# A two-layer encoder trunk on eight cores: where the pooling scale is built, which queue loads x, how many output buffers there are, and the order at the conv's and the kernel's end

## The chip, the cores and the metric

One Trainium2 chip, 8 cores, the same program on each: every core gets 2048 rows of the long prompt (with 32 rows of halo ahead of them) and 256 rows of running streams. Nothing is exchanged between the cores. The metric is the time of one execution in microseconds on the slowest core.

## The reference, cut to what matters

```python
def rmsnorm(x, g):
    xf = x.astype(jnp.float32)
    y = xf * lax.rsqrt(jnp.mean(xf * xf, axis=-1, keepdims=True) + EPS)
    return (y * g.astype(jnp.float32)).astype(x.dtype)

# pool_mixer: per group of 256 channels, mean of the last w rows (w = 2, 4, 8, 16) minus the row
out = jnp.einsum('blgc,gcd->blgd', d, w_pool).reshape(bsz, L, D_MODEL)
return out * pool_scale, u[:, N - POOL_STATE:]

# conv_mixer
b, c, v = jnp.split(h @ w_conv_in, 3, axis=-1)
u = c * v
y = conv_w[0] * uf[:, 0:L] + conv_w[1] * uf[:, 1:1 + L] + conv_w[2] * uf[:, 2:2 + L]
return (b * y) @ w_conv_out, uf[:, -(CONV_WIDTH - 1):]

# trunk
for i in range(2):
    h = rmsnorm(x, norm_mix[i])
    x = x + (pool_mixer(h) if i % 2 == 0 else conv_mixer(h))
    x = x + sqrelu_mlp(rmsnorm(x, norm_mlp[i]), w_up[i], w_down[i])   # relu(h @ w_up)**2 @ w_down
return rmsnorm(x, norm_final), new_pool, new_conv
```

D_MODEL is 1024 and the inner width of the MLP 4096.

## The kernel before, in words

**Tiles.** A core's rows are 18 tiles of 128 rows (0 to 15 the prompt, 16 and 17 the running streams) and one tile of 32 halo rows, number 18. The residual x stays in SBUF as float32 (`X`), the normalised and transposed rows as bf16 (`hT`). The weights are cut into 20 chunks: 8 of the first MLP, 4 of the conv, 8 of the second MLP. A chunk is 8 pieces of 512 KB, 4 (conv: 6) for the first product and the rest for the second. A piece comes by DMA (L1137) as float32, and GpSimd casts it to bf16 into one of two weight buffers `W` (L1093, L1096, L1102); the first eight pieces are staged in tiles 8 to 15 of `X`, so tile t of these can be loaded only once piece t - 8 is cast.

**Steps.** The work is a list of steps that `plan` writes once. Each step has a part on some engines:

- `xload`: the DMA of a tile of x, issued by ScalarE (L823).
- `pool_h`: ScalarE takes the row's mean square and its inverse root (L800, L803, L807), VectorE scales the row into bf16 `h` (L911).
- `pool_weights`: VectorE multiplies the pooling weights `wpf` by the scale `psb`, which a DMA brings as 128 x 1024 (L936); `pool_weights_s` is the same for the streams' tiles (L927).
- `pool_band`: TensorE multiplies h of a tile and of the tile before by a banded matrix (L668, L670); VectorE and ScalarE each copy one half out of PSUM (L946, L837). `pool_mix`: TensorE multiplies by the pooling weights (L689), VectorE adds to `X` (L955).
- `norm` and `turn`: ScalarE's sums, GpSimd's scaling (L1058), and a transposition, by TensorE (L702) for the first norm of an MLP and by DMA (L1147) for later ones.
- `up` and `down`: the MLP's two products (L714, L726) with relu on ScalarE (L850), the square on VectorE (L969) and the addition to `X` on VectorE (L988). `cin` and `cout` are the conv's two products (L762, L773), with ScalarE and VectorE working through L867, L1005, L876, L1010, L1013 and L1018 between them; `conv_state_out` transposes the conv's new state (L790).
- `final`: ScalarE's sums, then the scaling by VectorE (L1038) or, for six of the odd tiles, by GpSimd in two instructions (L1069, L1073) into one of two buffers `yo`, and a DMA to `y` (L1164). Final number k waits until the DMA of final k - 2 has landed.

**Order.** Each engine goes through its own steps in the list's order, except that for the first steps strings of letters in `FIRST` set each engine's order by hand (`lanes`). PSUM is used as a ring of 8 banks in TensorE's order: step k on TensorE waits until what is in the bank from step k - 8 has been taken out.

```python
            elif kind == "final" and not final_on_pool(s[1]):
                ...
                if k >= 2:
                    e.wait_ge(out_y[k % 2], 16 * (k // 2))
                e.wait_ge(act_rf, k + 1)
```

**The start.** SyncE issues the bands, the norm's columns, the scale `psb`, the pooling weights in two halves and the identity, waits until the second half has landed (L1132), and goes on with the weight pieces. ScalarE issues tiles 18, 0, 1 and 2 of x, then does tile 18's sums, issues 3 to 6, and so on. VectorE's first step after two memsets is `pool_weights(0)`.

## Time and profile before

| what | us |
|---|---|
| median of 3 runs | 1344.96 |
| lowest and highest run | 1344.35, 1428.33 |
| the profiled execution, its own time | 1344.32 |
| its span on the slowest core (5) | 1342.7 |
| spans of the 8 cores | 1339.2 to 1342.7 |
| TensorE busy | 1301.2 |
| VectorE, ScalarE, GpSimd busy | 844.6, 392.3, 297.6 |

The span runs from the first to the last instruction of the core. A row of the timeline gives start, duration, engine, line, operation, output and input, a count if several are merged, and in brackets the engine's idle time just ahead of it with what ended it. PE is TensorE, DVE VectorE, ACT ScalarE, POOL GpSimd, SP SyncE; a q behind the name is the engine's own queue of commands.

### The profile page before, as it was taken

What the parts mean: (1) busy time and instruction counts of PE and PEld (TensorE: products, weight loads), DVE (VectorE), ACT (ScalarE), POOL (GpSimd) and SP (SyncE); (2) the same over time, 40 slices, a digit from 0 to 9 for tenths busy, and PEclk for the clock granted to TensorE, in tenths of its full rate; (3) what the DMA queues carried; (4) which work ended last, traced back from release to release, by engine and by line L of the source; (5) the groups of instructions that cost most, each with busy time, mean ns of one, the idle gap of its engine ahead of it and who ended that gap; (6) DMA issues with size and microseconds to landing.
All of it is one profiled execution on the core that took longest, in us unless ns stands there. A gap on an engine that the chain in (4) does not pass through costs nothing.

```text
span 1342.7 us, 24646 instructions; the slowest of 8 cores (1339.2 to 1342.7 us)
## 1 busy us (share of the span) xinstructions
PE 1301.2 (97%) x7248; PEld 667.4 (50%) x7248; DVE 844.6 (63%) x1381; ACT 392.3 (29%) x881; POOL 297.6 (22%) x369
## 2 busy tenths in 40 slices
PE   3999999999999999999999998999999999999996
PEld 2666654445454545444454544444444444444563
DVE  5888555555555555568777777555555555555676
ACT  5773311111111113552222236311111111111164
POOL 1531131202020203343212115320202021111033
PEclk9999999999999999999999999999999999999998
DMA  8850052313040302453312127630404040311024
GB/s 255 247 159 7 11 168 95 95 32 124 4 126 1 126 1 79 99 119 101 125 32 95 48 48 137 163 99 28 126 0 126 1 126 32 94 53 43 1 116 167
DMA packets 68348, 117.88 MB, mean 88 GB/s; under 512 B 41913, under 2 KB 42169, under 8 KB 68226
## 3 DMA queue, kind: packets, MB, share of 16 engines
...
q14 instruction: 53, 0.43, 0.1%
...
## 4 chain that ended last, share of the span: by engine, by line
PE 95%; ACT 1%; DVE 1%; DMA 1%; issue 1%; SPq 0%; DVEq 0%; ACTq 0%
PE ps L714 37%; PE ps L726 37%; PE ps L762 13%; PE ps L773 4%; PE ps L689 1%; DMA wpf<-w_pool 1%; ACT junk L800 1%; PE ps L668 1%; PE ps L702 1%; DVE X L988 0%; PE ps L737 0%; ACT sd L803 0%; DVE yo L1038 0%; DMA y<-yo 0%; DVE h L911 0%
## 5 line engine op out<-in xcount | busy, mean ns | idle before, releaser
L714 PE MATMUL ps<-hT,W 128*128 128x512 bf16 (+2 forms) x2816 | 550.6, 341 | 0.6
L726 PE MATMUL ps<-W,aT 128*128 128x512 bf16 x2304 | 548.3, 379 | 1.6 <-DVE aT L969 1.5
L988 DVE TENSOR_TENSOR X<-ps,X 128x512 f32<-128x512 f32 x720 | 466.0, 683 | 11.8 <-PE ps L726 11.4
L969 DVE TENSOR_TENSOR aT<-ps,r 128x512 bf16<-128x512 f32 (+2 forms) x352 | 207.9, 594 | 382.6 <-ACT r L850 372.2
L714 PEld LDWEIGHTS ps<-hT,W 128*128 128x128 bf16 x2816 | 274.6, 98 | 242.2 <-issue 1.3
L850 ACT ACTIVATE r<-ps 128x512 f32<-128x512 f32 (+2 forms) x352 | 181.5, 519 | 726.2 <-PE ps L714 682.2
L726 PEld LDWEIGHTS ps<-W,aT 128*128 128x128 bf16 x2304 | 224.2, 98 | 253.0 <-issue 3.1
L1093 POOL TENSOR_SCALAR W<-stage,gcolsb 128x512 bf16<-128x512 f32 x120 | 82.7, 704 | 507.7 <-PE ps L714 409.2
L762 PE MATMUL ps<-hT,W 128*128 128x512 bf16 (+2 forms) x960 | 193.4, 358 | 0.1
L762 PEld LDWEIGHTS ps<-hT,W 128*128 128x128 bf16 x960 | 93.5, 98 | 95.2 <-issue 1.6
L1058 POOL TENSOR_SCALAR hb<-X,rs 128x1024 bf16<-128x1024 f32 (+1 forms) x56 | 62.8, 1124 | 176.6 <-ACT rs L807 150.0
L800 ACT ACTIVATE junk<-X 128x1024 bf16<-128x1024 f32 (+2 forms) x93 | 97.4, 1048 | 12.5 <-DMA X<-xin 4.6
L1096 POOL TENSOR_SCALAR W<-stage 128x1024 bf16<-128x1024 f32 x60 | 62.5, 1043 | 119.2 <-DMA stage<-wst 64.6
L1102 POOL TENSOR_SCALAR W<-stage,gcolsb 128x256 bf16<-128x256 f32 x96 | 49.3, 532 | 124.0 <-PE ps L762 52.3
L773 PE MATMUL ps<-W,gT 128*128 128x512 bf16 x288 | 70.2, 383 | 3.7 <-DVE gT L1018 3.7
L1010 DVE SCALAR_TENSOR_TENSOR yb<-u,cwb,yb 128x512 f32<-128x512 f32 (+1 forms) x40 | 30.1, 752 | 37.8 <-ACT yb L876 37.8
L876 ACT ACTIVATE yb<-u,cwb 128x512 f32<-128x512 f32 (+1 forms) x40 | 27.2, 680 | 79.1 <-DVE u L1005 79.1
L773 PEld LDWEIGHTS ps<-W,gT 128*128 128x128 bf16 x288 | 28.0, 98 | 36.6 <-issue 6.0
L1005 DVE TENSOR_TENSOR u<-ps,v_sb 128x512 f32<-128x512 f32 (+1 forms) x40 | 25.3, 633 | 13.5 <-ACT v_sb L867 5.4
L668 PE MATMUL ps<-bandsb,h 128*128 128x128 bf16 x128 | 14.2, 224 | 20.2 <-DVE h L911 20.0
L867 ACT COPY v_sb<-ps 128x512 f32<-128x512 f32 (+1 forms) x40 | 21.7, 543 | 34.0 <-PE ps L762 33.2
L1013 DVE SCALAR_TENSOR_TENSOR yb<-u,cwb,yb 128x512 f32<-128x512 f32 (+1 forms) x40 | 28.6, 714 | 4.5 <-DVE yb L1010 0.5
...
## 6 DMA issues: line engine op xcount, KB each, us to landing
stage<-wst SPq DMA_DIRECT2D x152, 512.0 KB, 4.2
...
hT<-hb SPq DMA_TRANSPOSE x37, 3.2
...
```

The source lines that it names most:

```text
L714: mm = e.matmul(bank(kp)[:, 0:n], w_up_of(ci % 2)[:, d, fb * 128:(fb + 1) * 128], hT[:, d, c0:c0 + n], start=d == 0, stop=d == 7)
L726: mm = e.matmul(bank(kp)[0:R, :], aT[it % 2][:, fb, off:off + R], w_down_of(ci % 2)[:, fb, dh * 512:(dh + 1) * 512], start=fb == 0, stop=f ...
L762: mm = e.matmul(bank(kp + x)[:, 0:n], w_cin_of(ci % 2)[:, sec, d, jj * 128:(jj + 1) * 128], hT[:, d, c0:c0 + n], start=d == 0, stop=d == 7)
L773: mm = e.matmul(bank(kp), gT[it % 2][:, jj, off:off + 128], w_cout_of(ci % 2)[:, jj, dh * 512:(dh + 1) * 512], start=jj == 0, stop=jj == 1)
L800: e.activation(out=junk[0:rows, :], in_=X[0:rows, t, :], func=AF.Square, accum_out=ss[0:rows, col:col + 1]).then_inc(act_st, 1)
L850: e.activation(out=r_sb[kr % 2][:, 0:n], in_=bank(kp)[:, 0:n], func=AF.Relu).then_inc(act_relu, 1)
L969: e.tensor_tensor(out=aT[it % 2][:, fb, 0:n], in0=bank(kp)[:, 0:n], in1=r_sb[kr % 2][:, 0:n], op=ALU.mult).then_inc(dve_ps, 1)
L988: e.tensor_tensor(out=x, in0=bank(kp)[0:R, :], in1=x, op=ALU.add).then_inc(dve_ps, 1)
L1058: e.tensor_scalar(out=hb[b][0:R, :], in0=X[0:R, t, :], scalar1=rs[0:R, col:col + 1], scalar2=1.0, op0=ALU.mult, op1=ALU.mult).then_inc(poo ...
L1093: op = e.tensor_scalar(out=w_up_of(ci % 2)[:, 2 * piece + a, :], in0=st[:, a * 512:(a + 1) * 512], scalar1=gcols[:, c:c + 1], scalar2=1.0, ...
L1096: op = e.tensor_scalar(out=w_down_of(ci % 2)[:, piece - 4, :], in0=st, scalar1=1.0, scalar2=1.0, op0=ALU.mult, op1=ALU.mult)
L1102: op = e.tensor_scalar(out=w_cin_of(ci % 2)[:, sec, 4 * half + a, :], in0=st[:, a * 256:(a + 1) * 256], scalar1=gcols[:, c:c + 1], scalar2 ...
```

## The change

1. The scale comes as one row of 1024 numbers (`psrow`, 4 KB). A new step `pool_scale` has TensorE multiply a column of ones by it, in two float32 matmuls of 1 x 128 by 1 x 512, and ScalarE copies the two banks to `psb`.
2. All tiles of x are loaded from SyncE's queue, among the other first loads, in an order of their own.
3. h of tiles 18 and 0 to 5 is scaled on GpSimd. VectorE keeps the other tiles.
4. `yo` has six buffers. The four new ones lie where the conv's buffers are, and wait for the conv's end.
5. `FIRST` has new strings for the start, on SyncE also with the loads of x, and further strings for the steps around the end of the conv and at the end of the kernel.

```diff
-    xloads(HALO, 0, 1)
+    xloads(HALO)
+    seq.append(("first_loads", 0))
+    seq.append(("pool_scale",))
+    xloads(0)
+    seq.append(("first_loads", 1))
+    xloads(1)
+    seq.extend([("first_loads", 2), ("first_loads", 3)])
...
+def h_on_pool(t):
+    return t in (18,0,1,2,3,4,5)
...
 FIRST = {
-    "pe": [
-        "bbbbmmmmbbbbbmmmmmbbbbbmmmbbbmmbttmtmmuutuuuuuuttmdddddddbuubbbuummmdddddtuutumuuuuubdbbdddttbbbbbmm",
+    "pe": {
+        0: ["bqbbbbbmmmmmmbbbmbbbmmtttmmmtuuuuuubuubbbbbmmmmmmddddtddtddbbuuuuumtttuuuddddddbbbbbbmmmbbmmuuuu",
...
+        731: ["ggcggccgggggggguuuujgggdddgugggugu"],
+        1184: ["udddduuuuudduudddddduuuuuuuddd"],
+    },
...
     def program_pe(e):
...
+            if kind == "pool_scale":
+                e.wait_ge(in_psrow, 16)
+                e.wait_ge(dve_set, 1)
+                for half in range(2):
+                    mm = e.matmul(bank(kp + half), ones, psrow[:, half * 512:(half + 1) * 512], start=True, stop=True)
+                    mm.then_inc(pe_ps, 1)
...
     def program_act(e):
...
-            if kind == "xload":
-                t = s[1]
...
-                e.dma_start(out=X[0:rows, t, :], in_=xin[XROW[t]:XROW[t] + rows, :]).then_inc(in_x[t], 16)
+            if kind == "pool_scale":
+                for half in range(2):
+                    e.wait_ge(pe_ps, kp + half + 1)
+                    e.copy(out=psb[:, half * 512:(half + 1) * 512], in_=bank(kp + half)).then_inc(act_ps, 1)
...
     def program_dve(e):
...
-                if k >= 2:
-                    e.wait_ge(out_y[k % 2], 16 * (k // 2))
+                wait_yo(e, k)
                 e.wait_ge(act_rf, k + 1)
...
     def program_pool(e):
...
+            if kind == "pool_h":
+                t = s[1]
+                rows = 32 if t == HALO else 128
+                e.wait_ge(act_r0, due("r0", s))
+                if t >= 4 and t != HALO:
+                    for half in range(2):
+                        e.wait_ge(pe_ps, due("pe", ("pool_band", t - 3, half)))
+                e.tensor_scalar(out=h0_of(t)[0:rows, :], in0=X[0:rows, t, :], scalar1=rs[0:rows, t:t + 1],
+                                scalar2=1.0, op0=ALU.mult, op1=ALU.mult).then_inc(pool_h0, 1)
...
     def program_sp(e):
-        e.dma_start(out=bands[:, 0:OFF_MAINS], in_=bands_d[:, 0:OFF_MAINS]).then_inc(in_bands, 16)
-        e.dma_start(out=gcols, in_=gcols_d).then_inc(in_gcols, 16)
-        e.dma_start(out=psb, in_=psb_d).then_inc(in_wpool[0], 16)
...
+            if kind == "xload":
+                t = s[1]
+                rows = 32 if t == HALO else 128
+                if 8 <= t < 16:
+                    e.wait_ge(pool_w, t - 7)
...
+def wait_yo(e, k):
+    if k >= NYO:
+        e.wait_ge(out_y[k % NYO], 16 * (k // NYO))
+    elif k >= 2:
+        e.wait_ge(pe_ps, chunk_all[11])
+        e.wait_ge(dve_ps, due("dv", cins[-1], 2))
+        e.wait_ge(act_u, C.total["uu"])
```

ScalarE at the start of the program, before (`junk` is the output of a tile's sums, the 32x1024 one is the halo tile's):

```order
L823 DMA X<-xin 32x1024
L823 DMA X<-xin 128x1024 x3
L828 ACTIVATE sd<-epsb 128x1
L800 ACTIVATE junk,ss<-X 32x1024
L803 ACTIVATE sd<-ss,epsb 32x1
L807 ACTIVATE rs<-sd 32x1
L823 DMA X<-xin 128x1024 x4
L800 ACTIVATE junk,ss<-X 128x1024
```

The same stretch of ScalarE after the change, up to tile 2's sums (`X<-ps` is the scale's copy to `psb`, `dTs` are the copies of the first two tiles' bands):

```order
L881 ACTIVATE sd<-epsb 128x1
L860 ACTIVATE junk,ss<-X 32x1024
...
L860 ACTIVATE junk,ss<-X 128x1024
L863 ACTIVATE sd<-ss,epsb 128x1
L867 ACTIVATE rs<-sd 128x1
L876 COPY X<-ps 128x512 x2
L890 CAST dTs_75<-ps 128x512
L890 CAST dTs_76<-ps 128x512
L860 ACTIVATE junk,ss<-X 128x1024
```

No DMA is left on ScalarE; the scale's two copies stand between tile 1's sums and the copies of the first bands, and tile 2's sums come behind all of them.

TensorE at the conv's end, before (`W_46` with `gT` is cout, `W_46` with `hT` cin, `W_45` with `hT` up of the next chunk; L790 is the state):

```order
L762 MATMUL ps<-hT,W_46 128x512 x24
L773 MATMUL ps<-W_46,gT_85 128x512 x8
L714 MATMUL ps<-hT,W_45 128x256 x8
L773 MATMUL ps<-W_46,gT_86 128x512 x4
L714 MATMUL ps<-hT,W_45 128x256 x8
L773 MATMUL ps<-W_46,gT_86 128x512 x4
```

and after:

```order
L822 MATMUL ps<-hT,W_46 128x512 x48
L833 MATMUL ps<-W_46,gT_85 128x512 x16
L774 MATMUL ps<-hT,W_45 128x256 x32
L850 MATMUL ps<-identfb,nconvT 10x128 x8
L833 MATMUL ps<-W_46,gT_86 128x512 x6
```

The last two cins stand side by side, and eight couts of the group before, four ups and the state now come between the last cin and the first cout that reads its `gT_86`; before, four couts and one up did.

VectorE at the kernel's end, before (`yo` is a final, `X<-ps,X` an addition to the residual):

```order
L988 TENSOR_TENSOR X<-ps,X 128x512
L1038 SCALAR_TENSOR_TENSOR yo_87<-X,rs,gfinb 128x1024
L1038 SCALAR_TENSOR_TENSOR yo_88<-X,rs,gfinb 128x1024
L988 TENSOR_TENSOR X<-ps,X 128x512 x4
L1038 SCALAR_TENSOR_TENSOR yo_87<-X,rs,gfinb 128x1024
L1038 SCALAR_TENSOR_TENSOR yo_88<-X,rs,gfinb 128x1024
```

and after:

```order
L1043 TENSOR_TENSOR X<-ps,X 128x512 x4
L1092 SCALAR_TENSOR_TENSOR yo_89<-X,rs,gfinb 128x1024
L1043 TENSOR_TENSOR X<-ps,X 128x512 x2
L1092 SCALAR_TENSOR_TENSOR yo_90<-X,rs,gfinb 128x1024
L1092 SCALAR_TENSOR_TENSOR yo_91<-X,rs,gfinb 128x1024
L1092 SCALAR_TENSOR_TENSOR yo_92<-X,rs,gfinb 128x1024
```

One final (tile 12) instead of two stands ahead of the last tile's additions, and the last four finals have four buffers.

## Rows read from the trace of the kernel before

**Rows 1.** The page's part 1: each engine's busy time in the span.

```profile
PE 1301.2 (97%) x7248; PEld 667.4 (50%) x7248; DVE 844.6 (63%) x1381; ACT 392.3 (29%) x881; POOL 297.6 (22%) x369
```

**Rows 2.** Who TensorE waited for: us in total, times, longest us.

```profile
PE ps L668 <- DVE h L911: 19.6, 5, 17.2
...
PE ps L689 <- DVE dTs L946: 2.7, 2, 2.1
```

**Rows 3.** Timeline of the first 22 us, all engines.

```profile
4.40 1.04 ACT L800 ACTIVATE junk<-X 32x1024 bf16<-32x1024 f32 x1
...
8.31 1.06 ACT L800 ACTIVATE junk<-X 128x1024 bf16<-128x1024 f32 x1 [2.09 <-issue]
...
14.09 1.67 DVE L936 SCALAR_TENSOR_TENSOR wp_p<-wpf,gcolsb,X 128x256 bf16<-128x256 f32 x4 [11.80 <-DMA wpf<-w_pool]
...
17.22 0.26 PE L668 MATMUL ps<-bandsb,h 128*128 128x128 bf16 x1 [17.22 <-DVE h L911]
...
18.34 1.67 DVE L936 SCALAR_TENSOR_TENSOR wp_p<-wpf,gcolsb,X 128x256 bf16<-128x256 f32 x4 [0.60 <-DMA wpf<-w_pool]
...
21.00 3.47 PE L689 MATMUL ps<-wp_p,dTs 128*128 128x256 bf16 x16
```

**Rows 4.** DMA queues of 32 to 38 us: packets, MB, share of 16 engines.

```profile
q1 hardware_dynamic: 617, 2.25, 101.7%
```

**Rows 5.** Timeline of 27 to 52 us, GpSimd and TensorE.

```profile
27.52 1.12 POOL L1058 TENSOR_SCALAR hb<-X,rs 128x1024 bf16<-128x1024 f32 x1 [26.83 <-ACT rs L807]
28.62 5.09 POOL L1093 TENSOR_SCALAR W<-X,gcolsb 128x512 bf16<-128x512 f32 x6
...
42.63 1.92 PE L714 MATMUL ps<-hT,W 128*128 128x256 bf16 x16
...
51.59 6.22 PE L726 MATMUL ps<-W,aT 128*128 128x512 bf16 x28
```

**Rows 6.** Timeline around the conv's end, 815 to 836 us.

```profile
821.44 0.59 ACT L867 COPY v_sb<-ps 128x512 f32<-128x512 f32 x1
...
822.08 1.04 PE L714 MATMUL ps<-hT,W 128*128 128x256 bf16 x8
...
825.59 0.69 DVE L1018 TENSOR_TENSOR gT<-ps,yb 128x512 bf16<-128x512 f32 x1
...
826.64 1.87 PE L773 MATMUL ps<-W,gT 128*128 128x512 bf16 x4 [3.52 <-DVE gT L1018]
...
829.90 1.03 PE L773 MATMUL ps<-W,gT 128*128 128x512 bf16 x4
...
834.23 1.04 PE L790 MATMUL ps<-identfb,nconvT 128*10 128x128 f32 x8
```

**Rows 7.** The same by stretches: us, busy of PE, PEld, DVE, ACT, POOL, granted clock, DMA.

```profile
826.50:828.30 1.80, 1.66 (x5) 0.59 (x6) 1.80 (x4) 1.62 (x5) 0.31 (x1) 0.50 0.83 286
828.30:829.90 1.60, 1.60 (x10) 1.16 (x9) 1.60 (x4) 0.82 (x4) 0.63 (x1) 0.54 1.56 198
```

**Rows 8.** Timeline of the last 23 us.

```profile
1319.59 2.36 POOL L1073 TENSOR_TENSOR yo<-yo,gfinb 128x1024 f32<-128x1024 f32 x1
...
1321.02 2.02 DVE L1038 SCALAR_TENSOR_TENSOR yo<-X,rs,gfinb 128x1024 f32<-128x1024 f32 x1 [0.64 <-ACT rs L807]
...
1327.31 3.61 PE L726 MATMUL ps<-W,aT 128*128 128x512 bf16 x16 [0.79 <-DVE aT L969]
...
1331.72 1.28 DVE L1038 SCALAR_TENSOR_TENSOR yo<-X,rs,gfinb 128x1024 f32<-128x1024 f32 x1 [1.96 <-DMA y<-yo]
1332.93 2.47 DVE L988 TENSOR_TENSOR X<-ps,X 128x512 f32<-128x512 f32 x4
...
1334.30 1.06 ACT L800 ACTIVATE junk<-X 128x1024 bf16<-128x1024 f32 x1 [4.42 <-DVE X L988]
...
1336.05 1.04 ACT L800 ACTIVATE junk<-X 128x1024 bf16<-128x1024 f32 x1
...
1337.97 1.29 DVE L1038 SCALAR_TENSOR_TENSOR yo<-X,rs,gfinb 128x1024 f32<-128x1024 f32 x1 [0.44 <-ACT rs L807]
```

More of the change, by code:

```diff
@@ L30 @@
 NH0 = 4
+NYO = 6
 OFF_MAIN, OFF_PREV, OFF_PREVH, OFF_H = 0, 512, 576, 640
@@ L357, in parts @@
     return ["act", "pool" if final_on_pool(s[1]) else "dve", "sp"]
-LETTERS = {"xload": "x", "piece": "w", "pool_weights": "p", "pool_weights_s": "v", "pool_state": "s", "pool_h": "h",
-           "small_loads": "l", "pool_band": "b", "pool_mix": "m", "npool": "o", "norm": "n", "turn": "t", "up": "u",
-           "down": "d", "down_halo": "a", "late_loads": "e"}
+LETTERS = {"xload": "x", "first_loads": "y", "piece": "w", "pool_scale": "q", "pool_weights": "p", "pool_weights_s": "v", "pool_state": "s",
+           "small_loads": "l", "pool_h": "h", "pool_band": "b", "pool_mix": "m", "npool": "o", "norm": "n", "turn": "t",
+           "up": "u", "down": "d", "down_halo": "a", "halo_sum": "k", "late_loads": "e", "cin": "c", "cout": "g",
+           "conv_state_in": "i", "conv_state_out": "j", "final": "f"}
@@ new lines @@
+    "dve": {
+        0: ["vpbbvpbmmmmmmbbbmmmtttmmthhmuuuuuubuubbmhmmmmmdddddttbdddvvuuutttmuuhhuuudddddhdbhbbhmmmmbuumuud",
+             "mmmmbddddtttdddddtmmutuuuhhuuouubbhhmmddddddddoddddbbtummmmuuuuudduuudduuoutmmdddddddddtdttuuuud",
+             "dddduuuuuuuuddddudadddduuudd"],
+        732: ["ggggcccggggggguuuugjggggdddgguuudugg"],
+        1189: ["duduuuuddduuuddddduffduuudfuudududdddfddf"],
+    },
+    "act": {
+        0: ["hhhqbbhhhhbnnbnnbbhhuuhuuuuuubbbnnnnhhnbuuuuuuuuhhhbbbbnuuuunnbnnhhuhuuuhuuuubbnnbbuuuuuuuuuuuun",
+             "nnu"],
+        291: ["ncnncccnnnuuuunnnnnuunuunnn"],
+        483: ["ufuuuuffffuuuuuf"],
+    },
@@ L385 @@
+    "pool": {
+        4: ["hhhwwnnwnnwwwwwwwnsnnnwwnwwww"],
+        152: ["nnnwwnnnnnwwnnnwwn"],
+    },
+    "sp": {
+        1: ["xxyyxxyxxwwwwywxxsxwwwwwxwwxxxwwwwxxxwxxlooo"],
+        153: ["wtttttjwttttwwwttt"],
+    },
 }
@@ L392, in lanes @@
         own = [s for s in seq if e in parts(s)]
-        text = "".join(FIRST.get(e, ""))
-        head, rest = own[:len(text)], own[len(text):]
-        by_kind = {c: [s for s in head if LETTERS[s[0]] == c] for c in set(text)}
-        out[e] = [by_kind[c].pop(0) for c in text] + rest
+        for n, text in FIRST.get(e, {}).items():
+            text = "".join(text)
+            steps = own[n:n + len(text)]
+            by_kind = {c: [s for s in steps if LETTERS[s[0]] == c] for c in text}
+            own[n:n + len(text)] = [by_kind[c].pop(0) for c in text]
+        out[e] = own
     return out
@@ L438, in build_program @@
     gfin_d = dram_in("gfin", [128, D])
-    psb_d = dram_in("psb", [128, D])
+    psrow_d = dram_in("psrow", [1, D])
     y_d = dram_out("y", [2304, D])
@@ L495, in build_program @@
     yo = [sb(f"yo{s}", [128, D], F32) for s in range(2)]
+    yo += [sb(f"yo{s + 2}", [128, D], F32, at=base + 4096 * (s + 1)) for s in range(4)]
     sconvT = sb("sconvT", [128, 64], F32)
@@ L503, in build_program @@
     psb = X[:, 16, :]
+    psrow = sb("psrow_sb", [1, D], F32, at=hb_at)
+    ones = sb("ones", [1, 128], F32, at=hb_at + 4096)
     hsf = X[:, 17, :]
@@ L541, in build_program @@
     out_npool, out_nconv = sem("out_npool"), sem("out_nconv")
-    out_y = [sem(f"out_y{s}") for s in range(2)]
+    out_y = [sem(f"out_y{s}") for s in range(NYO)]
     ups = [s for s in lane["act"] if s[0] == "up"]
@@ L893, in program_dve @@
     def program_dve(e):
+        e.memset(ones, 1.0).then_inc(dve_set, 1)
         e.memset(epsb, EPS).then_inc(dve_set, 1)
@@ L1052, in program_pool @@
                 old = hb_turned[s]
+                if old is None:
+                    e.wait_ge(pe_ps, due("pe", ("pool_scale",), 2))
                 if old is not None and old[2] == 1:
@@ L1163, in program_sp @@
                     e.wait_ge(dve_fin, due("fin_d", s))
-                e.dma_start(out=y_d[t * 128:t * 128 + 128, :], in_=yo[k % 2]).then_inc(out_y[k % 2], 16)
+                e.dma_start(out=y_d[t * 128:t * 128 + 128, :], in_=yo[k % NYO]).then_inc(out_y[k % NYO], 16)
         e.wait_ge(out_npool, 80)
         e.wait_ge(out_nconv, 16)
-        for b in range(2):
-            e.wait_ge(out_y[b], 16 * 9)
+        for b in range(NYO):
+            e.wait_ge(out_y[b], 16 * (18 // NYO))
     with nc.Block() as block:
```

106 lines of the change are left out of this document (54 added, 52 removed).

## The prediction, made before the changed kernel had run

> **What bounds the kernel now.** I read the page's totals first: TensorE is busy 1301.2 of the 1342.7 us [rows 1], so what is to be won here is in the 41.5 us in which it is not, plus what it loses at half speed. Then I asked who TensorE waited for, and read the timeline at each place. The idle time lies in three places. At the start TensorE stands still for 17.22 us [rows 2, 3]. At the end it is done at 1327.31 + 3.61 = 1330.9, and the core runs on for 11.8 us. In between there is one wait of 3.52 us at the conv's end [rows 6] and a few small ones, of which 0.79 us lies just before the last matmuls [rows 8]. From about 50 us on TensorE is full, so whatever it gains at the start stays gained, if its inputs keep up.
>
> The start: TensorE waits for VectorE's h, and VectorE had been standing at its first instruction, `pool_weights(0)`, until 14.09, because the first half of the pooling weights landed only then [rows 3]. Tile 0's sums began on ScalarE at 8.31 after 2.09 us of issuing loads, though they could have begun at 6.2 [rows 3]. So the 17.2 us are an order's, not the data's.
>
> The median of the runs is 1344.96, the profiled execution 1344.32. The sum goes from 1344.3.
>
> **Start, part by part.** Removed: a DMA of 512 KB for `psb`. At the 375 GB/s of [rows 4] (2.25 MB in 6 us) that frees 1.4 us of transfer. Moved: all loads of x to SyncE's queue. In [rows 4] that queue alone kept all 16 engines at work, so one queue is enough, and I cost the move itself at nothing. What stands behind what changes more: a tile of x now queues behind pieces of weights and the reverse.
>
> ScalarE: the halo tile's sums start at 4.40 as before, tile 0's at 6.2 and tile 1's 1.75 later, the distance of two tiles' sums in [rows 8] (1334.30 and 1336.05). From the start of sums to the scaling are 1.92 us (1336.05 to 1337.97, [rows 8]), and GpSimd's scaling takes 1.12 [rows 5]. So h of tile 0 is there at 6.2 + 1.9 + 1.1 = 9.3, and TensorE starts near 9.4 in place of 17.2. That 7.8 us is the upper end of this term, not its size, because a longer chain follows. Bands of tiles 0 and 1 took 17.22 to 21.00, so about 0.95 for each half of a tile [rows 3]. First half of tile 0: 9.4 to 10.4. Then the two float32 matmuls that spread the scale. No row shows one. The nearest float32 ones are L790: 8 of 128 columns in 1.04 us at full clock [rows 6], so 0.5 for 512 columns and 1.05 at half clock; the bf16 ones of 512 columns (4 in 1.03, [rows 6]) give a quarter of a microsecond as the other end. Two cost 0.5 to 2.1; I take 2.1, since float32 is what it is and the clock will be low. They end at 12.5. Then ScalarE copies (0.59 each, [rows 6]), TensorE does tile 0's other half until 13.5 and tile 1 until 15.4, ScalarE copies that until 16.0 and only now does tile 2's sums: h of tile 2 at 16.0 + 1.9 + 1.1 = 19.0, its bands until 20.9. Then the mixes, at the same 21 us as before, but with one tile's bands more behind them. VectorE's two times 1.67 us for the weights [rows 3] fit in between.
>
> ScalarE goes on with tiles 3, 4, 5: tile 5's sums start at 16.0 + 3 x 1.75 = 21.3, its h is done at 24.3. GpSimd has seven scalings now ahead of its first weights. From [rows 5] (six casts 5.09, two to a piece) a piece costs 1.7 and a norm 1.1: two pieces, two norms, a piece, two norms, a piece make 24.3 + 4 x 1.7 + 4 x 1.1 = 35.5. That is when the first `up` can go, and it went at 42.63 before [rows 5]. But before it stood behind the bands and mixes of tiles 6, 7 and the halo, and they now come after it: six half mixes at 0.43 (16 matmuls in 3.47 at half clock, [rows 3], so 4 in 0.43 at full) and some 1.5 of bands, 4.1 in all. The lead is 42.6 - 35.5 - 4.1 = **3.0 us**. The same at the first `down` (51.59, [rows 5]) gives nearly the same. Bounds: 0, if the lead is lost as below, and 7.8.
>
> The page "FP8 and Floating Point Precision" of the Trainium skill (TensorE Precision Notes) has a true FP32 matmul make four passes through the array. By it the two would cost about 3.4 us at half clock, and the lead would be 1.7 us.
>
> **Conv's end.** Before, the cout that reads the last `gT` had four couts and one up ahead of it, and waited 3.52 us [rows 6]. Now eight couts, four ups and the state stand there: 8 x 0.43 + 4 x 0.87 + 1.0 = 7.9 us of cover against some 6 from the last cin to gT (gT ends at 825.59 + 0.69 = 826.3, the last cin ended four couts ahead of the up of 822.08, at 820.4). The ring of PSUM banks holds too: the eighth cout wants the bank that gT empties, 3.0 us after the last cin, and gT can be made at 2. The wait goes. What goes with it: after it the granted clock was 0.50 and 0.54, the lower of TensorE's two levels, until 829.9 [rows 7]. Four couts' matmuls and one up took 3.26 us there (826.64 to 829.90) against 0.87 + 0.87 at full clock [rows 6], so 1.4 us. Together **4.9 us**; bounds 2.5 (a smaller wait comes up among the moved ups) and 5.0.
>
> **Kernel's end.** Six buffers take away the wait for out_y. The 0.79 us wait of [rows 8] goes as the last four ups stand together ahead of eight downs: **0.8 us**. Behind TensorE's end T: before, VectorE stood 1.96 us for a buffer, did two finals, then four additions (2.47 us), and two more finals; the last ended at 1337.97 + 1.29, which is T + 8.3, and 3.4 us later the span ended with the write [rows 8]. Now: tile 14's second addition ends at T - 1.0, final 12 at T + 0.3, the two last additions (0.62 each) at T + 1.6, and finals 13, 14, 15 at 1.29 each end at T + 5.4. Tile 15's sums are done by 1.6 + 1.9 = T + 3.5, so they hide. Gain 2.9, less 0.3 because three writes now follow each other closely: **2.6 us**. Bounds 1.2, if each write queues behind the last, and 3.5, if VectorE's finals also hid. GpSimd's finals and ScalarE's block of four tiles' sums behind up(106,0) lie beside some 6 us of downs whose banks are free; I cost them at nothing, and at 1 to 2 us if a bank is missing.
>
> **New waits.** The first 300 steps of every engine stand in another order, and the old one had waits of 2.7 us in two places and 2.4 in four [rows 2], which I leave out of the sum as a whole, since the new order has its own. x of tiles 10 to 12 now stands on SyncE behind pieces that wait for GpSimd. I take **-1.0 us**, bounds 0 and -3.
>
> Sum: 3.0 + 4.9 + 0.8 + 2.6 - 1.0 = 10.3; 1344.3 - 10.3 = **1334.0 us**.
>
> **Rivals.**
>
> *The start gives nothing.* Two TensorE products, two copies and three bands now stand ahead of tile 2's sums, so the mixes come no earlier, and TensorE, with gaps in its first 20 us, is at half rate longer. For it: the chain above meets the mixes at the same 21 us. Against: VectorE is rid of seven scalings in the stretch where it was the slow one. 1344.3 - 7.3 = 1337.0.
>
> *The start gives nearly all.* If the copies fit in and ScalarE is never late, TensorE keeps 7.5 of its 7.8 us: 1344.3 - 7.5 - 7.3 = 1329.5. Against: GpSimd's casts, which a start at 9.4 doesn't move.
>
> *GpSimd and VectorE in each other's way.* VectorE's final took 2.02 us where it began beside GpSimd's 2.36 us instruction, and 1.28 where GpSimd was still [rows 8]. GpSimd's seven scalings now lie beside VectorE's weights. At three such meetings of up to 1.1 us on the chain to h of tiles 2 to 5, the lead of 3.0 shrinks to 0.2: 1336.8. The page "SBUF — State Buffer" of the Trainium skill (Who interferes with whom) says that the two engines share one pair of ports as a lock, against a VectorE instruction with two SBUF inputs; by that rule, this trace agrees.
>
> *Slower.* SyncE is one queue in order. The loads of tiles 10 to 12 stand behind pieces (1,2) and (1,3), and these wait until GpSimd has cast (1,0) and (1,1), which stand behind seven scalings, four norms and eight pieces. If a cast is late by more than the time ScalarE needs to come to tile 10, TensorE runs out of bands. Three such waits like the conv's, 3.5 us and 1.4 of half clock each, with a start that gives nothing, make 1344.3 - 7.3 + 3 x 4.9 = 1351.7. It decides from two waits on (more than 7.3 us). Against: by my times (1,0) is cast near 42 us, and tile 10's sums come after 50.
>
> *The change does not do what it says*: the row of the scale or the ones are late and the first bands' rest waits. This would be the first rival's number.
>
> **How the numbers follow.** My forecast 0.50, the start gives nothing 0.20, gives nearly all 0.14, the two engines' clash 0.11, slower 0.05. Low end: head 6, conv 5.0, the wait 0.8, the end 3.5: 1344.3 - 15.3 = 1329. High end: the start nothing, conv 3.5, the wait 0.8, end 1.2, new waits -2: 1341. What can be told from no change for this kernel is about 2%, 27 us. All of TensorE's idle time is 41.5, and no case comes near 27, so nearly all of the chance lies within 2%: faster 0.01, same 0.97, slower 0.02.
>
> **What would show it.** Right: TensorE's first matmul near 9.4 us; first `up` matmul near 35.5; no wait at L833 for gT and no granted clock of 0.5 near 820; the span ending some 9 us after TensorE's last matmul. Wrong: a first `up` after 38; a wait for a load of x after 50 us; a new wait of over 2 us anywhere behind 60 us; float32 matmuls of more than 1.1 us each.

## The result, and the profile after

The changed kernel takes 1338.31 us, the median of 4 runs (1338.12 to 1338.55), against 1345.34 for the kernel before in the same comparison. The ratio is 0.9949, with a 95% interval from 0.9936 to 0.9962: some 6.9 us less by the ratio (5.1 to 8.6 by its interval), where 10.3 were forecast. That is clear of no change at all, but far inside the 2% that the prediction named. The ratios and intervals here, and what is said of several executions, rest on those in which no group of cores ran slow. Its profiled execution took 1338.16 us, with spans of 1333.1 to 1336.6 us; core 0 is the slowest and the one shown below.

The page's part 1, beside [rows 1]: TensorE has 31.8 us in which it is not busy, in place of 41.5.

```profile
PE 1304.8 (98%) x7252; PEld 669.7 (50%) x7252; DVE 841.9 (63%) x1375; ACT 392.8 (29%) x883; POOL 305.9 (23%) x376
```

Who TensorE waited for (total, times, longest). This answers to [rows 2]:

```profile
PE ps L728 <- POOL h L1106: 15.3, 2, 11.4
PE ps L762 <- POOL hb L1123: 1.8, 1, 1.8
PE ps L833 <- DVE X L1043: 0.9, 1, 0.9
PE ps L749 <- DVE dTs L1001: 0.9, 1, 0.9
...
PE ps L786 <- DVE X L1043: 0.6, 1, 0.6
...
PE ps L786 <- DVE aT L1024: 0.3, 1, 0.3
```

The wait for gT of 3.5 us is gone from the long end of the list. In its place stands one of 0.9 for `X` at the couts (L833). The longest is still the first, now 11.4.

The timeline of the first 39 us, core 0, against [rows 3, 5]:

```profile
7.91 1.06 ACT L860 ACTIVATE junk<-X 128x1024 bf16<-128x1024 f32 x1 [2.72 <-DMA X<-xin]
...
11.39 0.27 PE L728 MATMUL ps<-bandsb,h 128*128 128x128 bf16 x1 [11.39 <-POOL h L1106]
...
12.65 3.76 PE L698 MATMUL ps<-psrow_sb,ones 1*128 1x512 f32 x4
...
14.79 0.58 ACT L876 COPY X<-ps 128x512 f32<-128x512 f32 x1 [3.33 <-PE ps L698]
15.48 0.76 DVE L981 TENSOR_TENSOR hT<-wpf,X 128x256 bf16<-128x256 f32 x2 [13.07 <-ACT X L876]
...
16.50 0.58 ACT L876 COPY X<-ps 128x512 f32<-128x512 f32 x1 [1.12 <-PE ps L698]
...
19.51 1.06 ACT L860 ACTIVATE junk<-X 128x1024 bf16<-128x1024 f32 x1
...
22.88 0.27 PE L728 MATMUL ps<-bandsb,h 128*128 128x128 bf16 x1 [3.94 <-POOL h L1106]
...
38.78 5.40 PE L774 MATMUL ps<-hT,W 128*128 128x256 bf16 x48 [0.18 <-DVE X L1010]
```

Follow ScalarE. Tile 0's sums stand right behind the halo's, as the new order has it, but they begin at 7.91 and not at 6.2: the bracket says that the load of x was late, not the engine. Then the two float32 matmuls (four records, x4) hold TensorE for 3.76 us and ScalarE's copies with it; the second copy begins at 16.50, and VectorE's weights had waited for the first. Tile 2's sums start at 19.51, and TensorE waits 3.94 us for its h. The first `up` comes at 38.78.

The conv's end, TensorE and VectorE, against [rows 6]:

```profile
818.71 3.76 PE L833 MATMUL ps<-W,gT 128*128 128x512 bf16 x16
822.47 3.65 PE L774 MATMUL ps<-hT,W 128*128 128x256 bf16 x32
825.96 1.04 PE L850 MATMUL ps<-identfb,nconvT 128*10 128x128 f32 x8
826.83 0.59 PE L833 MATMUL ps<-W,gT 128*128 128x512 bf16 x2
828.38 1.02 PE L833 MATMUL ps<-W,gT 128*128 128x512 bf16 x4 [0.95 <-DVE X L1043]
```

```profile
821.03 0.69 DVE L1073 TENSOR_TENSOR gT<-ps,yb 128x512 bf16<-128x512 f32 x1
821.64 4.27 DVE L1043 TENSOR_TENSOR X<-ps,X 128x512 f32<-128x512 f32 x7
825.83 0.75 DVE L1024 TENSOR_TENSOR aT<-ps,r 128x256 bf16<-128x256 f32 x2
826.88 0.76 DVE L1024 TENSOR_TENSOR aT<-ps,r 128x256 bf16<-128x256 f32 x2 [0.30 <-ACT r L903]
827.55 0.68 DVE L1043 TENSOR_TENSOR X<-ps,X 128x512 f32<-128x512 f32 x1
```

gT is ready at 821.72, long before the cout at 826.83 reads it. But the next cout wants the bank of the eighth cout, and VectorE empties that one only at 827.55 + 0.68, behind the four squares (`aT`). The granted clock of a stretch there, against [rows 7] (busy times first, the clock third from the end), is whole:

```profile
826.00:828.20 2.20, 1.43 (x12) 0.77 (x9) 1.90 (x6) 1.75 (x4) 1.10 (x1) 1.00 0.77 130
```

The kernel's end, against [rows 8]: TensorE's last two blocks and VectorE.

```profile
1320.26 3.61 PE L786 MATMUL ps<-W,aT 128*128 128x512 bf16 x16 [0.58 <-DVE X L1043]
1324.19 3.61 PE L786 MATMUL ps<-W,aT 128*128 128x512 bf16 x16 [0.32 <-DVE aT L1024]
```

```profile
1326.79 1.28 DVE L1092 SCALAR_TENSOR_TENSOR yo<-X,rs,gfinb 128x1024 f32<-128x1024 f32 x1
1327.98 1.28 DVE L1043 TENSOR_TENSOR X<-ps,X 128x512 f32<-128x512 f32 x2
1329.18 3.69 DVE L1092 SCALAR_TENSOR_TENSOR yo<-X,rs,gfinb 128x1024 f32<-128x1024 f32 x3
```

TensorE ends at 1327.80, the three finals at 1332.87, 5.1 us behind it (8.3 before), and the span 3.7 us later.

**By stages.** One core can mislead, since the cores differ by 3.5 us. So here is the mean over the eight cores, each value from the start of a line's first or last matmul in the timeline of that core (`tail`: from the start of the last matmul to the span's end; the last column is the slowest core's span):

| kernel | first matmul | first up | first cin | first cin to last matmul | tail | span, mean | slowest |
|---|---|---|---|---|---|---|---|
| before | 17.05 | 42.70 | 568.54 | 761.07 | 11.41 | 1341.02 | 1342.7 |
| after | 10.26 | 37.98 | 566.44 | 759.46 | 9.29 | 1335.19 | 1336.6 |
| gain | 6.79 | 4.72 | 2.10 | 1.61 | 2.12 | 5.83 | 6.1 |

2.10 + 1.61 + 2.12 = 5.83: the start, the middle with the conv's end, the tail. The experiments take these three apart; each expectation states its own theories.

### The profile page after: what moved, and what is told of

Read it like the earlier page. It is cut to its first block, busy times and chain, and to the rows that moved or that the text cites. A ratio compares the mean times of both kernels' runs of the same rounds, so it can differ in the third digit from the quotient of the medians.

```text
span 1336.6 us, 24715 instructions; the slowest of 8 cores (1333.1 to 1336.6 us)
## 1 busy us (share of the span) xinstructions
PE 1304.8 (98%) x7252; PEld 669.7 (50%) x7252; DVE 841.9 (63%) x1375; ACT 392.8 (29%) x883; POOL 305.9 (23%) x376
## 4 chain that ended last, share of the span: by engine, by line
PE 95%; DVE 1%; ACT 1%; issue 1%; DMA 1%; POOL 1%; DVEq 0%; ACTq 0%; SPq 0%; POOLq 0%
PE ps L774 37%; PE ps L786 37%; PE ps L822 13%; PE ps L833 4%; PE ps L749 1%; PE ps L728 1%; ACT junk L860 1%; PE ps L762 1%; DMA X<-xin 0%; DVE X L1043 0%; POOL W L1166 0%; PE ps L797 0%; DMA stage<-wst 0%; DVE yo L1092 0%; PE ps L698 0%
## 5 line engine op out<-in xcount | busy, mean ns | idle before, releaser
L833 PE MATMUL ps<-W,gT 128*128 128x512 bf16 x288 | 70.1, 379 | 1.6 <-DVE X L1043 0.9
L833 PEld LDWEIGHTS ps<-W,gT 128*128 128x128 bf16 x288 | 27.5, 98 | 36.4 <-issue 6.2
L863 ACT ACTIVATE sd<-ss,epsb 128x1 f32<-128x1 f32 (+2 forms) x93 | 27.4, 295 | 9.4 <-ACT junk L860 1.1
```

The source lines that it names most:

```text
L833: mm = e.matmul(bank(kp), gT[it % 2][:, jj, off:off + 128], w_cout_of(ci % 2)[:, jj, dh * 512:(dh + 1) * 512], start=jj == 0, stop=jj == 1)
```

## Experiments: the parts alone

**The start alone.** The changed kernel with two output buffers and without the strings for the conv's end and the kernel's end, on all five engines:

```diff
-NYO = 6
+NYO = 2
...
-        731: ["ggcggccgggggggguuuujgggdddgugggugu"],
-        1184: ["udddduuuuudduudddddduuuuuuuddd"],
```

> Only the start of the change (scale by TensorE, all x on SyncE, h on GpSimd, the start's order), with two output buffers and the old orders at the conv's and the kernel's end. Theory A, read from the two traces by the first cin matmul of each core (567.7 to 569.1 before, 564.9 to 567.8 after): the start is worth 1 to 2 us, so 1343.5 against 1345.0. Theory B, the start gives nothing on the slowest core: 1345.0. Theory C, it gives the 3 us I forecast and they are lost later in the changed kernel: 1342.0. First up matmul: 38 to 39 us in all of them; what tells them apart is the first cin matmul of each core.

**The conv's order alone**, put on the kernel before:

```diff
+LATE = {
+    "pe": [(730, "ggcggccgggggggguuuujgggdddgugggugu")],
+    "dve": [(739, "ggggcccggggggguuuugjggggdddgguuudugg")],
...
```

> The kernel before with the new orders around the conv's end alone. Theory A: the 3.5 us wait for gT goes, a new one of 0.9 us comes, and on the cores that fell to half clock there before (0, 2, 4 and 5 in the profile) another 1.4 us comes back: 1345.0 - 4.0 = 1341.0 if such a core is the slowest. Theory B: the half clock is not tied to the wait and appears elsewhere: 1342.4. The granted clock at 820 to 835 us on the 8 cores tells them apart.

**Six buffers alone**, on the kernel before:

```diff
-                if k >= 2:
-                    e.wait_ge(out_y[k % 2], 16 * (k // 2))
+                wait_yo(e, k)
```

> The kernel before with six output buffers and nothing else. Theory A: VectorE no longer stands 1.96 us for a buffer ahead of the last additions; the two finals ahead of them stay, so the time from TensorE's last down to the end falls from 12.2 to 10 us: 1343.0. Theory B (the buffers are worth nothing, the order is): 1345.0. The 0.8 us wait of TensorE before the last downs stays in both.

**Six buffers and the order at the end**, on the kernel before:

```diff
+LATE = {
+    "pe": [(1183, "udddduuuuudduudddddduuuuuuuddd")],
+    "dve": [(1196, "duduuuuddduuuddddduffduuudfuudududdddfddf")],
+    "act": [(501, "ufuuuuffffuuuuuf")],
+}
```

> The kernel before with six output buffers and the new order at the kernel's end. Theory A: tail behind TensorE's last down 12.2 to 9.3 us, and TensorE's wait of 0.8 us replaced by two of 0.3 and 0.6 us as in the changed kernel, so 1345.0 - 2.8 = 1342.2, 0.8 less than with the buffers alone. Theory B: the order adds nothing to the buffers: the same as the kernel with six buffers alone.

Measured, as ratios to the kernel before (1345.4 us in this comparison), with the same stages:

| kernel | us | ratio, 95% | first cin | to last matmul | tail | slowest |
|---|---|---|---|---|---|---|
| start | 1342.44 | 0.9979 (0.997 to 0.9989) | 566.42 | 761.40 | 10.29 | 1340.1 |
| conv's order | 1341.6 | 0.9974 (0.9963 to 0.9985) | 568.66 | 758.48 | 10.89 | 1339.1 |
| six buffers | 1344.48 | 0.999 (0.998 to 0.9999) | 568.99 | 762.09 | 10.39 | 1343.5 |
| six buffers, end's order | 1343.02 | 0.9984 (0.9975 to 0.9993) | 568.25 | 762.95 | 8.94 | 1342.9 |

The start alone gives the 2.1 us at the first cin that it gives in the whole change, and 1.1 us of its gain on the mean is tail. The conv's order gives 2.6 us in the middle, the buffers with the end's order 2.5 in the tail. By the ratios the three have 2.8 + 3.5 + 2.2 = 8.5 us together, more than the 6.9 of the whole. On the mean of the cores in the profiled executions it is 2.9 + 3.0 + 0.9 = 6.8 against 5.8; the last is so small because that run has the longest middle stage. Part of the excess is a microsecond that is counted twice, the long tail: before, cores 4 to 7 end 12.2 to 12.6 us after the start of the last matmul, cores 0 to 3 only 10.3 to 10.5. On cores 4 to 7 GpSimd's finals wait for a write, and VectorE's final after them; of core 5, in the last 45 us:

```profile
POOL yo L1069 <- DMA y<-yo: 15.4, 4, 5.2
DVE yo L1038 <- DMA y<-yo: 2.0, 1, 2.0
```

On cores 0 to 3 there is no such wait. In the run of the start alone, though it has two buffers, VectorE has it on no core (GpSimd waits once, 3.6 to 3.7 us, on cores 0, 1, 3 and 7), and the tail is 10.2 to 10.5 everywhere. With six buffers nothing waits for a write on any core. With the conv's order alone cores 4, 6 and 7 still have the long tail. So in these executions, one of each kernel, either of two edits removes the same 2 us. Which cores have it is not fixed, as far as spans can tell: in the profiled execution of the kernel before, cores 4 to 7 take 2.1 us longer than cores 0 to 3 on the mean, in 46 other executions of it between 1.7 less and 1.4 more. What makes a core fall into that wait stays open.

Against the expectations: the start alone met theory C's 1342.0 (1342.44) and not its reason, as the first cin gained 2.1 us and not 3. The conv's order met theory A (1341.0, measured 1341.6; the granted clock stays whole). Six buffers gave 0.9 us where theory A had 2.0 and B nothing. The end's order brought 1.5 us over the buffers, where theory A had 0.8.

The end's order by itself takes 10.39 to 8.94, and nothing from TensorE: its wait ahead of the last downs, 0.8 before, comes back as two:

```profile
PE ps L744 <- DVE X L1006: 0.6, 1, 0.6
PE ps L744 <- DVE aT L987: 0.3, 1, 0.3
```

(the run with the end's order, core 5, from 840 us on.)

The conv's order alone has on all eight cores the 0.9 us wait that the whole change has; core 4, the slowest:

```profile
PE ps L783 <- DVE X L998: 0.9, 1, 0.9
```

The clock is the other half of that term. The kernel before, 826 to 829 us, cores 4 and 6:

```profile
core 4: us, PE busy (x) PEld busy (x) DVE busy (x) ACT busy (x) POOL busy (x), PEclk, DMA share, GB/s
826.00:829.00 3.00, 2.33 (x8) 1.05 (x9) 3.00 (x7) 2.72 (x7) 0.83 (x1) 0.54 0.57 183
...
core 6: us, PE busy (x) PEld busy (x) DVE busy (x) ACT busy (x) POOL busy (x), PEclk, DMA share, GB/s
826.00:829.00 3.00, 2.20 (x15) 1.42 (x16) 3.00 (x6) 2.72 (x8) 1.08 (x2) 1.00 0.70 218
```

Both had waited 3.7 us for gT; one then works near 1.2 GHz, the other at 2.4, and shows it in 8 against 15 matmuls. Four of the eight cores (0, 2, 4, 5) were below full clock, the slowest among them. With the start alone it was four as well, others (0, 1, 3, 5), with the buffers alone seven, with the end's order all eight; in each of these the long wait was there, 3.2 to 3.7 us. With the conv's order it was none: ten kernels of this study have it, and none of their 80 cores is below 1.00 between 815 and 836 us. The middle stage follows: 761.1 and 761.4 with four cores, 762.1 with seven, 763.0 with eight. Within one execution it is 761.9 us on the cores that fell and 760.3 on the others in the kernel before, 762.6 and 760.3 with the start alone. So the half clock cost 1.6 to 2.3 us there, not 1.4, and where there was none the conv's order gave 1.8 (760.3 to 758.5).

**A second half clock, which no forecast and no expectation had**, lies between 30 and 42 us. The changed kernel from 36 to 38 us, cores 3 and 4:

```profile
core 3: us, PE busy (x) PEld busy (x) DVE busy (x) ACT busy (x) POOL busy (x), PEclk, DMA share, GB/s
36.00:38.00 2.00, 2.00 (x15) 1.63 (x14) 1.23 (x2) 1.81 (x6) 2.00 (x4) 0.50 1.00 324
...
36.00:38.00 2.00, 1.82 (x22) 1.54 (x20) 1.94 (x3) 1.78 (x5) 1.93 (x3) 1.00 1.03 358
```

(the second row is core 4.) Cores 3, 5 and 7 fell, and take 556.8 to 556.9 us from the first matmul to the first cin, the other five 555.7 to 555.9. TensorE had waited 1.8 us shortly before on all eight. The kernel before has it too, on five cores (1, 2, 3, 6, 7), near a wait of 2.1 us that all eight have, and so have one to seven cores of every kernel here. It costs about 1.1 us in the changed kernel, and three of its four slowest cores are those that fell.

## Experiments: what held the start back

**The scale by DMA again**, without float32 matmuls, in the changed kernel:

```diff
-    psrow_d = dram_in("psrow", [1, D])
+    psrow_d = dram_in("psrow", [128, D])
...
-        0: ["bqbbbbbmmmmmmbbb
+        0: ["bbbbbbmmmmmmbbb
```

> The changed kernel with the scale brought as 128 x 1024 by a DMA again, in the place of the row of 4 KB; no float32 matmuls and no copies on ScalarE. Theory A (the 3.8 us of float32 matmuls and ScalarE's wait for them stand on the chain to tile 2's sums): these start at 13 to 14 us instead of 19.5, the first up at 35 to 36 instead of 38.8 (core 0), the time 1 to 2 us less than the changed kernel's 1338.3. Theory B (the 512 KB that the row saves are worth more): the loads behind them land 1.5 us later, first up at 39 or later, 1338.3 or more.

**The scale in bf16**, as a high and a low part that VectorE makes of the row:

```diff
+        e.tensor_copy(out=ps_hi, in_=psrow).then_inc(dve_hl, 1)
+        e.wait_ge(dve_hl, 1)
+        e.tensor_tensor(out=ps_lo, in0=psrow, in1=ps_hi, op=ALU.subtract).then_inc(dve_hl, 1)
...
-                    mm = e.matmul(bank(kp + half), ones, psrow[:, half * 512:(half + 1) * 512], start=True, stop=True)
+                    e.matmul(bank(kp + half), ones, ps_hi[:, half * 512:(half + 1) * 512], start=True, stop=False)
+                    mm = e.matmul(bank(kp + half), ones, ps_lo[:, half * 512:(half + 1) * 512], start=False, stop=True)
```

The scale keeps 16 of its 24 bits of mantissa in this form.

> The changed kernel with the scale's row split by VectorE into two bf16 rows (its rounded value and the rest), spread by four bf16 matmuls that add up instead of two float32 ones. Theory A: 4 x 0.43 = 1.7 us at half clock for 3.8, so tile 2's sums start near 17.5 instead of 19.5 and the first up comes 2 us earlier; 1336.5 to 1337. Theory B (not on the chain): no difference.

**Tile 0 of x from ScalarE's queue:**

```diff
+        e.dma_start(out=X[0:128, 0, :], in_=xin[XROW[0]:XROW[0] + 128, :]).then_inc(in_x[0], 16)
         for s in lane["act"]:
```

> The changed kernel with tile 0 of x issued by ScalarE at its start, the other tiles from SyncE. Theory A (tile 0 lands late, at 7.9 us, because it is the third load that SyncE issues and shares the start with those behind it): lands near 7, TensorE starts 0.5 to 1 us earlier, but tile 2's sums hardly move, since the float32 matmuls and tile 1 stand between: 1338.0. Theory B (one queue was too little at the start): the first matmul near 9.4 on all cores, and the time 1.5 us less.

**Tile 2's sums ahead of the scale's copies:**

```diff
-        0: ["hhhqbbhhhh
+        0: ["hhhhqbbhhh
```

> The changed kernel with one letter moved in ScalarE's order: tile 2's sums ahead of the scale's two copies. Theory A (the 3.9 us wait of TensorE ahead of tile 2's bands is ScalarE's order): tile 2's h at 15 us instead of 22.6, the wait is gone, the mixes start near 20 instead of 23.9, and the first up comes 1.7 to 2 us earlier, since tiles 3 to 5 follow one sum earlier: 1336.5. Theory B (GpSimd's casts and the loads set the first up): mixes earlier, first up the same, 1338.3.

| kernel | us | ratio, 95% | first matmul | first up | first cin | tail |
|---|---|---|---|---|---|---|
| after | 1338.31 | 0.9949 (0.9936 to 0.9962) | 10.26 | 37.98 | 566.44 | 9.29 |
| scale by DMA | 1337.01 | 0.9938 (0.9926 to 0.995) | 11.59 | 36.20 | 564.70 | 9.31 |
| scale in bf16 | 1336.12 | 0.9934 (0.9922 to 0.9946) | 10.19 | 36.09 | 564.51 | 9.46 |
| tile 0 by ScalarE | 1337.55 | 0.9944 (0.9932 to 0.9957) | 10.05 | 37.70 | 566.04 | 8.75 |
| tile 2 first | 1338.77 | 0.9953 (0.994 to 0.9966) | 9.94 | 38.24 | 566.60 | 9.26 |

The float32 matmuls are the piece of the start that can be had back. Either way of avoiding them brings the first cin 1.7 to 1.9 us forward, about what they exceeded my 2.1 by (3.76 - 2.1). The intervals of the five ratios overlap, so it is these stages that tell the kernels apart, and they are of one execution each. With the scale by DMA TensorE even starts 1.3 us later and is 1.7 ahead at the cin, so the first matmul says little. In the bf16 run (core 4) the four products and the copies stand so:

```profile
12.50 0.58 PE L702 MATMUL ps<-ps_hi,ones 1*128 1x512 bf16 x1
...
13.60 0.59 ACT L881 COPY X<-ps 128x512 f32<-128x512 f32 x1 [2.94 <-PE ps L703]
13.73 0.63 PE L703 MATMUL ps<-ps_lo,ones 1*128 1x512 bf16 x1
...
17.46 1.06 ACT L865 ACTIVATE junk<-X 128x1024 bf16<-128x1024 f32 x1
```

From 12.50 to 14.36, 1.9 us for all four; tile 2's sums at 17.46 (19.51 on core 0 of the changed kernel). The page "FP8 and Floating Point Precision" of the Trainium skill (TensorE Precision Notes) has a true FP32 matmul make four passes; of the two prices that the forecast gave, the estimate by that page, 3.4 us, is near the 3.76 measured, so the trace agrees with it.

Tile 0 from another queue moves the first cin by 0.4 us only. The largest part of what this run gains (0.5 us) is in its tail, which no theory had expected; a later experiment takes that up.

Tile 2 first gains nothing, and theory A fell (its 1336.5 stands against 1338.77). On core 2, the slowest of that run:

```profile
15.24 1.06 ACT L860 ACTIVATE junk<-X 128x1024 bf16<-128x1024 f32 x1 [4.74 <-DMA X<-xin]
...
16.98 1.06 ACT L876 COPY X<-ps 128x512 f32<-128x512 f32 x2
...
22.55 2.44 DVE L991 SCALAR_TENSOR_TENSOR wp_p<-wpf,gcolsb,X 128x256 bf16<-128x256 f32 x4
...
23.05 2.93 POOL L1106 TENSOR_SCALAR h<-X,rs 128x1024 bf16<-128x1024 f32 x2 [1.03 <-ACT rs L867]
...
25.35 4.42 PE L749 MATMUL ps<-wp_p,dTs 128*128 128x256 bf16 x20 [2.94 <-DVE wp_p L991]
```

Tile 2 of x had not landed, so ScalarE stood at its sums for 4.74 us with the scale's copies behind them. VectorE's weights came late, and beside GpSimd's two scalings they took 2.44 in place of 1.67, the scalings 2.93 in place of 2.24. TensorE then waited for the weights. First ups lay between 36.0 and 41.1 us on the eight cores, 36.6 to 39.1 in the changed kernel: an order that hangs on one load's landing.

## Experiments: the conv's new wait, and the tail

**Both edits of the start together:**

> The changed kernel with two edits of the start together: the scale spread by bf16 matmuls (high and low part), and tile 0 of x issued by ScalarE. Theory A (both shorten the same chain of ScalarE one after the other, so they add): alone they gave 2.2 and 0.8 us, together 3.0: 1335.3 us, ratio 0.9927; first up on the slowest core 36.5 in place of 39.1, first cin 565.2 in place of 567.8. Theory B (behind them stands something that neither moves, the landing of tile 2 of x or GpSimd's first casts): 1336.1 as with bf16 alone, first up still at 37.2 on the slowest core.

**The eighth cout's addition ahead of the squares** on VectorE:

```diff
-        732: ["ggggcccggggggguuuugjggggdddgguuudugg"],
+        732: ["ggggcccgggggggguuuujggggdddgguuudugg"],
```

> The changed kernel with one letter of VectorE's string at the conv's end moved: the eighth cout's addition stands ahead of the four squares of the ups, not behind them. Theory A (the new wait of 0.95 us for X at cout, which the forecast did not have, is the eighth addition's place in VectorE's order): that wait is gone, the downs behind wait up to 0.3 us for aT, gain 0.6 to 0.9: 1337.5 us, ratio 0.9944. Theory B (VectorE is simply late there, as gT came a microsecond later than I took): the wait moves to aT or to the next addition with the same size, 1338.3 us, ratio 0.9949.

**All three:**

> The changed kernel with the three edits together: bf16 for the scale, tile 0 by ScalarE, the eighth cout's addition first. What TensorE gains early it keeps, so by theory A of the two runs before 3.0 + 0.7 = 3.7 us less than the changed kernel: 1334.6 us, ratio 0.9922. By their theories B both nothing beyond bf16 alone: 1336.1 us, ratio 0.9934.

| kernel | us | ratio, 95% | first up | first cin | to last matmul | tail |
|---|---|---|---|---|---|---|
| bf16 and tile 0 | 1335.85 | 0.9927 (0.9912 to 0.9941) | 36.66 | 565.27 | 758.65 | 8.75 |
| eighth cout first | 1337.75 | 0.9944 (0.9931 to 0.9956) | 37.95 | 566.39 | 759.23 | 9.38 |
| all three | 1335.14 | 0.9922 (0.9908 to 0.9935) | 36.65 | 565.23 | 758.05 | 8.78 |

The eighth cout's place is the wait's cause. Of that run, core 2:

```profile
827.53 1.46 PE L833 MATMUL ps<-W,gT 128*128 128x512 bf16 x6
829.29 2.75 PE L786 MATMUL ps<-W,aT 128*128 128x512 bf16 x12 [0.30 <-DVE aT L1024]
```

Three couts now go in one piece, and 0.30 for aT is all that stands behind: 0.95 - 0.30 = 0.65 us. The run's time moved by about that (0.0005 of 1345, 0.7 us), which is inside the intervals; what settles the cause is the wait in the trace, which is gone on all eight cores. What it is worth is less certain: the middle stage is only 0.2 us shorter here than in the changed kernel, 0.6 shorter in the run with all three than in that with bf16 and tile 0.

The first run met theory A's ratio exactly, and yet theory A is wrong. It said that the two edits of the start add up, with the slowest core's first up at 36.5 and first cin at 565.2. They came at 37.7 and 567.4, and on the mean the first cin is 565.27, behind the 564.51 of bf16 alone. So the edits did not add at the start. Of the 0.8 us behind, 0.6 are there at the first matmul (10.8 on the mean, 10.2 with bf16 alone), for a reason that I have not found, and the slowest core's 567.4 holds a half clock besides: cores 4, 5 and 7 fell between 34 and 40 us and took 555.1 to 555.9 us from there to the first cin, the others 553.8 to 554.4. What adds is the tail, 8.75 against 9.46. Without the stages the number would have confirmed a wrong reason. The run with all three meets its ratio as well, 0.9922, and is to be read the same way: 0.6 us of it is the middle stage, the conv's wait; at the start it has what bf16 alone has, less 0.7.

**One small DMA on ScalarE's queue.** This asks what the tail hangs on:

```diff
+        e.dma_start(out=psrow, in_=psrow_d).then_inc(in_psrow, 16)
         for s in lane["act"]:
...
-                    e.dma_start(out=psrow, in_=psrow_d).then_inc(in_psrow, 16)
```

> The changed kernel with bf16 for the scale and the eighth cout's addition first, and with one DMA, the scale's row of 4 KB, issued by ScalarE in place of SyncE; all tiles of x stay on SyncE. The kernels with any DMA on ScalarE's queue end 8.7 us after the last downs begin on the mean of the cores, those with all on SyncE's 9.3 to 9.5, though the last writes are SyncE's in all. Theory A (that a second queue exists is what shortens the last writes): the tail is 8.8, first cin at 564.5 as with bf16 alone, and the time 1336.1 - 0.6 (the conv's wait) - 0.6 (the tail) = 1334.9 us, ratio 0.9922. Theory B (tile 0's 512 KB on the other queue, not the queue itself): the tail stays 9.4, 1335.5 us, ratio 0.9927.

1333.79 us, ratio 0.9912 (0.9895 to 0.9929); first cin 564.34, to the last matmul 758.14, tail 8.77, slowest span 1332.3. Theory A's tail (8.8) and first cin (564.5) are met; the time is 1.1 us less than its 1334.9. By its median it is also the fastest kernel of the study, clear of the kernel before and of the changed one, though not of the runs with bf16, whose intervals overlap with its own. "The last downs begin" in this expectation means the start of the last matmul, as in the tables.

Where the 0.6 us are shows on all cores. In the ten kernels with the end's order the last final ends 5.0 to 5.1 us after TensorE. From there to the span's end, the last write, it is 3.8 to 4.0 us on the mean in the five whose DMAs are all SyncE's, and 3.3 to 3.5 in the other five. Core 3 of this run, whose span ends at 1331.8, so 3.2 us behind these finals (core 0 of the changed kernel: 3.7):

```profile
1324.90 3.66 DVE L1102 SCALAR_TENSOR_TENSOR yo<-X,rs,gfinb 128x1024 f32<-128x1024 f32 x3
```

All of these writes are SyncE's own, and the other DMA was done 1300 us earlier. But a second queue as such is not shown to be the cause. Without the end's order it is the other way round: 3.1 us in the run of the start alone, which has every DMA on SyncE, and 3.4 to 3.5 in the kernel before, with the conv's order and with six buffers, whose loads of x are ScalarE's.

## Why the prediction was right or wrong

- **What bounds the kernel.** Held: the time moved by what TensorE's idle stretches and its half clock gave, by 0.5% and not near 2%. 1338.3 against 1334.0, with the range 1329 to 1341 around it.
- **TensorE starts near 9.4.** On the mean 10.26, on the slowest core 11.39. The step that failed is "tile 0's at 6.2": I put the sums where ScalarE was free and did not ask when the load would have landed. They began at 7.91 on core 0, and at 5.1 to 7.9 over the cores. Where tile 0 was early, on cores 3 and 4, the bands' load was what TensorE waited for last (9.9 and 9.3 us). So "an order's, not the data's" was too strong, and the trace of before already showed a load that was late: tile 1's sums waited for theirs until 11.66, where the forecast had them start near 8.0. Core 5 of the kernel before:

```profile
11.66 1.06 ACT L800 ACTIVATE junk<-X 128x1024 bf16<-128x1024 f32 x1 [1.51 <-DMA X<-xin]
```

- **Two float32 matmuls cost 2.1.** Mis-sized: 3.76, 1.9 each, past the 1.1 each that the text set as a sign of error. The nearest row was of 128 columns with 128 rows in the array at full clock and read back to back; scaling it by columns and clock was not enough. The half clock that I took there is not shown either: 16 matmuls in 3.47 us are a slow pace, but the granted clock of that stretch (21.0 to 24.4 us, before) reads 1.00, and so it does during the float32 matmuls. With the load, 1.7 + 1.7 = 3.4 us, this is the whole distance from the first up forecast (35.5) to the one measured (38.78).
- **The lead of 3.0 and the new waits of -1.0.** The sum, 2.0, is what the first cin shows (2.10), but by two errors that cancel: on the mean the first up came 4.7 us earlier, not 7.1, and from there to the cin 2.6 were given back, not 4.1 + 1.0. That the sum fits is luck. The new waits did not come as feared: those for dTs fell to 0.9 and 0.3 and no load of x was waited for after 50 us. One of 1.8 us came ahead of the first `up`, with the second half clock behind it on three cores.
- **Conv's end, 4.9.** The largest miss. The wait for gT went, and the ring was the step that failed: "the eighth cout wants the bank that gT empties" looked at one bank and left out the order in which VectorE empties the couts' own, 0.95 us on every core. And the 1.4 us of half clock were taken as the kernel's, from one core; four of eight cores had them (1.6 to 2.3 us each). The conv's order alone gave 2.6 in the stage, 3.5 in time. The slowest cores of before, 4 and 5, paid both the clock and the long tail, which fits the difference, but rests on one execution.
- **The wait ahead of the last downs, 0.8.** Nothing: it came back as 0.58 and 0.32. I had named no work that would keep VectorE ahead of the ups that now stand together.
- **Kernel's end, 2.6.** Held: finals at 5.1 us behind TensorE (5.4 forecast), the span 8.8 behind it (11.8 before), 3.0 on the slowest core and 2.1 on the mean. The run of the end's order shows the finals' part, 1.45 of it; the write buffers' part existed on four cores only.
- **The rivals.** "The start gives nothing" has the nearest number, 1337.0 against 1338.3, but its mechanism did not happen: the start gave 2.1, and what was missing lay at the conv and before the last downs. The clash of GpSimd and VectorE is real at the start, yet decided only in the run with tile 2 first; at the kernel's end it shows in the changed kernel too, two finals in 4.63 (1.28 each elsewhere) beside GpSimd's two instructions:

```profile
1312.89 4.63 DVE L1092 SCALAR_TENSOR_TENSOR yo<-X,rs,gfinb 128x1024 f32<-128x1024 f32 x2
```

```profile
1314.36 2.09 POOL L1133 TENSOR_SCALAR yo<-X,rs 128x1024 f32<-128x1024 f32 x1
```

  The slower case, three waits behind SyncE's queue, did not occur.
- **What stays open.** The middle stage is 1.0 us longer in the whole change (759.46) than with the conv's order alone (758.48). Waits of 0.3 to 0.6 for gT on some cores are part of it, the 0.1 of the last downs another; the rest I cannot place.
- **Slips in the arithmetic.** 6.2 + 1.9 + 1.1 is 9.2, not 9.3; 3.26 less 2 x 0.87 is 1.5, not 1.4; three meetings of 1.1 us would leave nothing of the lead of 3.0, not 0.2. None moves the forecast by more than 0.2 us.
